# A three-layer mixer kernel: last four products in one block, second weight tiles split ahead, and the squares and decays of the delta-rule projections on GpSimd

**Profile.** One profiled execution on the slowest core, in us unless ns is written; L12 is line 12 of the kernel. 1 busy time (PEld: TensorE's weight loads), 2 busy tenths in 40 slices (PEclk: granted clock), 3 DMA queues, 4 the chain that ended last, 5 costly groups with the idle time before them and its releaser, 6 DMA issues. The chain is left out here.

```text
span 2831.2 us, 37621 instructions
## 1 busy us (share of the span) xinstructions
PE 2636.0 (93%) x15331; PEld 2220.0 (78%) x15331; DVE 1666.4 (59%) x2729; ACT 1007.4 (36%) x1392; POOL 55.4 (2%) x108
## 2 busy tenths in 40 slices
PE   7999888999999999899999999989888898989997
PEld 3888787888888888755579989866678886767786
DVE  4888774467677766443347657565655563444634
ACT  4226445332212232344343323246422222344532
POOL 0100000000000000000000000000000000000000
PEclk9999999999999999999999999999999998999999
DMA  6640002222343333210024434212200000221232
GB/s 236 193 151 16 23 8 75 97 83 90 118 143 112 97 104 96 86 34 15 1 97 127 158 125 127 97 60 67 85 16 16 16 8 17 88 71 64 72 106 76
DMA packets 61950, 231.62 MB, mean 82 GB/s; under 512 B 6865, under 2 KB 9553, under 8 KB 61138
## 3 DMA queue, kind: packets, MB, share of 16 engines
q1 hardware_dynamic: 46802, 174.68, 18.7%
q0 software_dynamic: 14976, 54.53, 6.1%
HBM read 227.08 MB, written 2.10 MB: 81 GB/s over the span
## 5 line engine op out<-in xcount | busy, mean ns | idle before, releaser
L378 DVE TENSOR_TENSOR w_lo<-w_raw,w_hi 128x1024 fp32r<-128x1024 f32 (+4 forms) x284 | 346.9, 1221 | 390.9 <-ACT w_hi L337 388.5
L337 ACT ACTIVATE w_hi<-w_raw 128x1024 fp32r<-128x1024 f32 (+4 forms) x284 | 297.7, 1048 | 224.0 <-PE late_acc L459 87.2
L459 PE MATMUL mid_acc<-mid_h_hi,w_hi 128*128 128x258 f32 x832 | 279.4, 336 | 1.5 <-DVE mid_od_fq L627 1.0
L459 PE MATMUL mid_acc<-mid_h_hi,w_lo 128*128 128x258 f32 x832 | 279.0, 335 | 0.0
L459 PE MATMUL mid_acc<-mid_h_lo,w_hi 128*128 128x258 f32 x832 | 277.1, 333 | 0.0
L459 PE MATMUL late_acc<-late_h_hi,w_hi 128*128 128x258 f32 x704 | 199.3, 283 | 0.0
L459 PE MATMUL late_acc<-late_h_hi,w_lo 128*128 128x258 f32 x704 | 198.4, 282 | 0.0
L459 PE MATMUL late_acc<-late_h_lo,w_hi 128*128 128x258 f32 x704 | 197.7, 281 | 0.0
L459 PEld LDWEIGHTS mid_acc<-mid_h_hi,w_hi 128*128 128x128 f32 x832 | 157.3, 189 | 19.3 <-issue 2.4
L459 PEld LDWEIGHTS mid_acc<-mid_h_lo,w_hi 128*128 128x128 f32 x832 | 157.5, 189 | 18.6 <-issue 1.2
L459 PEld LDWEIGHTS mid_acc<-mid_h_hi,w_lo 128*128 128x128 f32 x832 | 156.8, 188 | 16.1
(11 more groups left out here) (563 smaller groups left out, 6262.1 us busy)
## 6 DMA issues: line engine op xcount, KB each, us to landing
w_raw<-in_up SPq DMA_DIRECT2D x88, 512.0 KB, 3.5
mid_side_raw<-in_ada_t POOLq DMA_DIRECT2D x48, 512.0 KB, 3.8
w_raw<-in_down SPq DMA_DIRECT2D x32, 704.0 KB, 4.0
qvz_side_raw<-in_ada_t POOLq DMA_DIRECT2D x32, 512.0 KB, 3.8
w_raw<-in_dn_qkv SPq DMA_DIRECT2D x25, 512.0 KB, 3.3
late_side_raw<-in_ada_t POOLq DMA_DIRECT2D x24, 512.0 KB, 4.0
w_raw<-in_da SPq DMA_DIRECT2D x18, 512.0 KB, 3.2
w_raw<-in_ev_qvz SPq DMA_DIRECT2D x16, 512.0 KB, 3.6
```

Source lines behind the costliest of these rows:

```text
L337: nc.scalar.activation(K.whi[:, g % 2, 0:width], K.raw[:, g % 2, 0:width], ACT.Copy).then_inc(K.hi_done, 1)
L378: nc.vector.tensor_tensor(K.wlo[:, g % 2, 0:width], K.raw[:, g % 2, 0:width], K.whi[:, g % 2, 0:width].bitcast(F32), ALU.subtract).then_in ...
L459: last = nc.tensor.matmul(self.acc[i % len(self.acc)][:, at:at + width], left[:, j, cols], right[k][:, moving:moving + width], start=(k == ...
```

**Old kernel.**

| what | value |
|---|---|
| time, median of three | 2831.43 us |
| profiled execution / its span | 2832.98 / 2831.2 us |
| PE, DVE, ACT, POOL busy | 93%, 59%, 36%, 2% of the span |
| granted TensorE clock, mean of the run | 0.979 |
| granted clock, 1835 to 1903 us (start of dq) | 0.95 |
| granted clock, 1903.2 to 1933.2 us (four tiles of dq with norms) | 0.94 |
| granted clock, 2020.4 to 2042.2 us (last tiles of dq, no norms) | 1.00 |
| longest waits of TensorE in the tail: pb, po, pgb behind a block's end | 2.7, 1.8, 0.9 us |
| waits on w_lo elsewhere: late_acc (od_out), mid_acc | 2.7 us (one), 2.4 us (two) |

**Computes.**

```python
def second_block(x, c, norm_w, ada_w, ada_b, w_in, conv_w, a_log, dt_bias, dn_norm_w,
              w_proj_a, w_proj_b, w_out, final_norm_w):
        ...
        h = rms_norm_2(x, norm_w[l]) * (1.0 + scale[:, None]) + shift[:, None]
        proj = h @ w_in[l]
        (qa, ka, va, za, beta_in, a_in, qb, kb, vb, zb, ga, gb) = jnp.split(proj, split_points, axis=-1)

        qkv = causal_dwconv_silu(jnp.concatenate([qa, ka, va], axis=-1), conv_w[l])
        qa, ka, va = jnp.split(qkv, [DN_QK_WIDTH, 2 * DN_QK_WIDTH], axis=-1)
        q_dn = l2_normalize(qa.reshape(b, s, DN_HEADS, DN_DK))
        k_dn = l2_normalize(ka.reshape(b, s, DN_HEADS, DN_DK))
        ...
        g = -jnp.exp(a_log[l].astype(jnp.float32)) * jax.nn.softplus(
            a_in.astype(jnp.float32) + dt_bias[l].astype(jnp.float32))
        o_a = gated_delta_rule(q_dn, k_dn, v_dn, g, beta).astype(x.dtype)
        ...
        y_b = (o_b * w_g[..., None].astype(o_b.dtype)).reshape(b, s, ATTN_WIDTH) * jax.nn.silu(zb)
        y_b = y_b @ w_proj_b[l]

        merged = jax.nn.sigmoid(ga) * y_a + jax.nn.sigmoid(gb) * y_b
        x = x + gate[:, None] * (merged @ w_out[l])
    return rms_norm_2(x, final_norm_w)
```

**Modification.** In dq the squares and nine of the small operations on the decays go to GpSimd; VectorE keeps the shift, the fold, the maximum and the reciprocal. ScalarE's root of four tiles starts just after a weight split, a tile later than before, and the sums move to match. Three flows (`evg`, `ovb` and the last of the first block's feed-forward) split two weight tiles of their successors in place of one, with more filler matmuls behind two of them. The last four products share one block, two accumulators and a common order, each flow but the last splitting two tiles for the next.

```diff
                 f = Flow(K, c, "evg", A["ev_g"], H, DT, h_hi, h_lo, 0, TOK, copy_out(K, g, ACT.Silu), [],
-                         (A["ev_out"], DT))
+                         (A["ev_out"], DT), then=2)
...
-                        K.keep_busy(r.ps[H % 2][:, 0:P], 12)
+                        K.keep_busy(r.ps[H % 2][:, 0:P], 20)
...
-                         [], nxt, acc=acc, parts=T // P, after=after)
+                         [], nxt, acc=acc, parts=T // P, after=after, then=then)
...
             f3 = ByToken(K, c, "ovb", A["od_vb"], 2, 2, 3 * P, kv_hi, kv_lo, TOK,
                          lambda p, i: vt[:, p, i * 3 * P:(i + 1) * 3 * P], (A["od_out"], DT), acc, f2,
-                         (four_.done, 2))
+                         (four_.done, 2), then=2)
...
+                    K.keep_busy(ro.ps[:, 0:P], 8)
...
         ff = FeedForward(K, c, "f1", x, CTX, LAT, s0, A["up1"], A["down1"], col("conv_w1"), col("conv_b1"),
-                         [(CTX, TOK, mods(5, 0))], ((A["dn_qkv"], DT), 1), acc, oo, hid_hi, hid_lo, pairs, side,
+                         [(CTX, TOK, mods(5, 0))], ((A["dn_qkv"], DT), 2), acc, oo, hid_hi, hid_lo, pairs, side,
...
+
+    def root_times(self):
+
+        return [(i + 4) * DT + at for i in range(self.Q - 1, 16, self.Q) for at in (1.7, 12)]
+
+    def norm_pool(self, pool):
+        nc, silu_done = self.nc, self.flow.more[4]
         for i in range(16):
-            at = (i + 3) * DT
-            out += [at + 0.5, at + (8.3 if i % self.Q == 0 else 5.5 if i % self.Q == 1 else 3.5)]
-            if i % self.Q == self.Q - 1:
-                out += [at + 4.5, at + 6.5]
-        return out
+            pool.wait_ge(silu_done, i + 1)
+            if i >= 2:
+                pool.wait_ge(self.total, i - 1)
+            nc.gpsimd.tensor_tensor(self.sq[:, i % 2, :], self.dst[:, i, :], self.dst[:, i, :],
...
-                                     bias=self.K.eps[:, 0:1]).then_inc(self.logged, 1)
-                act.wait_ge(self.logged, i // Q + 1)
-                nc.scalar.activation(self.roots[:, :, :], self.roots[:, :, :], ACT.Exp,
-                                     scale=-0.5).then_inc(self.rooted, 1)
-                yield
-                yield
+        nc, Q = self.nc, self.Q
+        for b in range(16 // Q):
+            act.wait_ge(self.total, (b + 1) * Q)
+            if b:
+                act.wait_ge(self.normed, b)
+            self.K.log_and_exp()
+            nc.scalar.activation(self.roots[:, :, :], self.ps[:, :].rearrange("p (q t) -> p q t", q=Q), ACT.Ln,
+                                 bias=self.K.eps[:, 0:1]).then_inc(self.logged, 1)
+            act.wait_ge(self.logged, b + 1)
+            nc.scalar.activation(self.roots[:, :, :], self.roots[:, :, :], ACT.Exp, scale=-0.5).then_inc(self.rooted, 1)
+            yield
+            yield
 
     def norm_pe(self, pe):
         nc, Q = self.nc, self.Q
         for i in range(16):
-            yield
             pe.wait_ge(self.squared, i + 1)
...
-                yield
-                yield
 
     def norm_dve(self, dve):
         nc, Q = self.nc, self.Q
-        for i in range(16):
-            yield
-            yield
-            if i % Q == Q - 1:
-                yield
-                dve.wait_ge(self.rooted, i // Q + 1)
-                tiles = self.dst[:, i - Q + 1:i + 1, :]
-                nc.vector.tensor_tensor(tiles, tiles, self.roots[:, :, :], ALU.mult).then_inc(self.normed, 1)
-                yield
-
-    GATE_TIMES = (8.6, 10.6, 12.6, 16.6, 32.4, 36.4)
+        for b in range(16 // Q):
+            yield
+            dve.wait_ge(self.rooted, b + 1)
+            tiles = self.dst[:, b * Q:(b + 1) * Q, :]
+            nc.vector.tensor_tensor(tiles, tiles, self.roots[:, :, :], ALU.mult).then_inc(self.normed, 1)
+            yield
+
+    GATE_TIMES = (8.6, 13.6, 19.2, 26.6, 44.4, 48.4)
+
+    def gates_pool(self, pool):
+        nc, H, z, e_log, ab = self.nc, DN_HEADS, self.z, self.e_log, self.ab
+        pool.wait_ge(self.rate, 1)
+        nc.gpsimd.tensor_scalar(e_log[:, 1:2], e_log[:, 0:1], -1.0, None, ALU.mult).then_inc(self.neg_rate, 1)
+        pool.wait_ge(self.tail, 1)
+        nc.gpsimd.tensor_scalar(z[:, 2, :], z[:, 1, :], 1.0, None, ALU.add).then_inc(self.up, 1)
+        pool.wait_ge(self.up, 1)
+        nc.gpsimd.tensor_scalar(z[:, 3, :], z[:, 2, :], -1.0, None, ALU.add).then_inc(self.back, 1)
+        pool.wait_ge(self.back, 1)
+        nc.gpsimd.tensor_tensor(z[:, 3, :], z[:, 1, :], z[:, 3, :], ALU.subtract).then_inc(self.lost, 1)
+        pool.wait_ge(self.inv, 1)
+        pool.wait_ge(self.lost, 1)
+        nc.gpsimd.tensor_tensor(z[:, 3, :], z[:, 3, :], z[:, 4, :], ALU.mult).then_inc(self.kept, 1)
+        pool.wait_ge(self.pos, 1)
+        pool.wait_ge(self.kept, 1)
+        nc.gpsimd.tensor_tensor(z[:, 6, :], z[:, 6, :], z[:, 3, :], ALU.add).then_inc(self.soft, 1)
+        pool.wait_ge(self.soft, 1)
+        pool.wait_ge(self.ln_up, 1)
+        nc.gpsimd.tensor_tensor(z[:, 6, :], z[:, 6, :], z[:, 5, :], ALU.add).then_inc(self.summed, 1)
+        pool.wait_ge(self.neg_rate, 1)
+        pool.wait_ge(self.summed, 1)
+        nc.gpsimd.tensor_scalar(ab[0:H, :], z[:, 6, :], e_log[:, 1:2], None, ALU.mult).then_inc(self.g_done, 1)
 
...
-        dve.wait_ge(self.tail, 1)
-        nc.vector.tensor_scalar(z[:, 2, :], z[:, 1, :], 1.0, None, ALU.add).then_inc(self.up, 1)
...
-        dve.wait_ge(self.neg_rate, 1)
...
-        order = merged(even(p.flow.slots, 0, p.flow.slots), p.norm_times(), p.GATE_TIMES)
+        order = merged(even(p.flow.slots, 0, p.flow.slots), p.sum_times(), p.root_times(), p.GATE_TIMES)
...
+            @block.gpsimd
+            def _(pool):
+                p.gates_pool(pool)
+                p.norm_pool(pool)
+
...
-                weave(order, p.flow.dve(dve), p.norm_dve(dve), p.gates_dve(dve))
+                weave(order, p.flow.dve(dve), iter(()), p.norm_dve(dve), p.gates_dve(dve))
...
                 K.keep_busy(p.unread, 14)
...
@@ -3609,52 +3613,22 @@
...
+            m_hi, m_lo = (E.at(f"m_{part}", m * DT * LAT * 4, [P, DT, LAT], F32R) for m, part in ((1, "hi"), (2, "lo")))
+            prod, square = lse[:, 0:2, :], lse[:, 2:5, :]
...
+            def sigmoid(act, g, i):
                 act.wait_ge(g.mm_done, i + 1)
                 if i >= 2:
                     act.wait_ge(g.more[0], i - 1)
+                elif g is not g1:
+                    act.wait_ge(g1.more[0], DT - 1 + i)
                 g.took(nc.scalar.activation(sig[:, i % 2, :], g.out(i), ACT.Sigmoid), i)
...
 
             def lower(dve, g, i):
@@ -3675,10 +3651,44 @@
                 dve.wait_ge(in_upper, i + 1)
...
+            with ExitStack() as c:
+                w = Weighed(K, ob, lse, zb, b_hi, b_lo, qkv[:, 20:22, :], qkv[:, 22:24, :])
+                acc = [c.enter_context(nc.psum_tensor(f"tail_acc{j}", [P, LAT], F32)) for j in range(2)]
+                rms_ps = c.enter_context(nc.psum_tensor("tail_rms_ps", [P, 1024], F32))
+                g1 = Flow(K, c, "pga", A["gate_a"], DT, DT, h_hi, h_lo, 0, LAT, [(0, sigmoid)], [(0, gate_a)],
+                          (A["proj_b"], 6), "used", acc=acc, then=2)
+                g2 = Flow(K, c, "pb", A["proj_b"], DT, 6, b_hi, b_lo, 0, LAT, copy_out(K, yb, ACT.Copy), [],
+                          (A["gate_b"], DT), acc=acc, after=g1, then=2,
+                          ready=[[(w.lo_done, k // 2 + 1)] for k in range(6)])
+                g3 = Flow(K, c, "pgb", A["gate_b"], DT, DT, h_hi, h_lo, 0, LAT, [(0, sigmoid), (2, upper)],
+                          [(0, gate_b), (2, lower)], (A["w_out2"], DT), "used summed_up in_upper in_lower", acc=acc,
+                          after=g2, then=2)
+                g4 = Flow(K, c, "po", A["w_out2"], DT, DT, m_hi, m_lo, 0, LAT, [],
+                          add_gated(K, x, [(CTX, TOK, mods(2, 0))], CTX), None, rms_of=x, acc=acc, after=g3,
+                          square=square, rms_ps=rms_ps, ready=[[(g3.more[3], k + 1)] for k in range(DT)])
+
+                flows, begin, times = [g1, g2, g3, g4], 0.0, []
+                for f, tile in zip(flows, (5.6, 4.2, 5.6, 5.6)):
+                    times.append(even(f.slots, begin, begin + (f.n + 1) * tile))
+                    begin += f.n * tile
+                order = merged(even(w.slots, 0, 43), *times)
+                with K.block() as block:
+                    @block.sync
+                    def _(sp):
+                        for f in flows:
+                            weave([], f.sp(sp))
+
+                    @block.scalar
+                    def _(act):
+                        weave(order, w.act(act), *[f.act(act) for f in flows])
...
+                        weave(order, iter(()), *[f.pe(pe) for f in flows])
```

(72 more changed lines are left out.)

**Predicted.** TensorE was taken to bound both reworked stages, losing only waits for split weights and joints between blocks; 13 + 8 + 7 + 2 = 30 us saved, from 2831.4 to 2801 us, range 2790 to 2816.

**Outcome.** The edit hardly moved the run time (-0.35%).

The changed kernel takes 2820.52 us (median of 20 runs), the kernel before 2831.65 us (20 runs in the same comparison). The ratio is 0.9965, 95% interval 0.9952 to 0.9978, so the change saves about 10 us (6 to 14) where 30 were forecast. The profiled execution has a span of 2817.5 us, 13.7 less than the 2831.2 before; single executions of one kernel spread over some 20 us, so what follows compares stages inside the traces, of which each kernel has one. Of the twelve small operations on the decays eight, and not nine, run on GpSimd in the changed kernel.

What follows compares the result with a forecast made beforehand.

Steps and rivals of the forecast that it cites:

- The step that read one wait wrongly: Start of dq: the 5.3 us wait is the second weight tile split behind the norm; splitting it ahead removes it.
- The step that took the decays as removed: Start of dq: decays leave VectorE, where they push w_lo back; with the early weight split, 8 us saved.
- the way to a slower kernel: dq: GpSimd's squares slow VectorE's convolution or come late, 3 us per tile, 48 us, about 2849 us; slower: 0.04.
- The step that gave the next split a whole tile of slack: dq, sixteen normed tiles: root behind a split, squares on GpSimd; of about 15 us of losses, 13 us saved.
- the lower clock: dq, tiles with norms: a lower clock (0.94) follows each wait, part of the 4.5 us lost per four tiles.
- The tail and the joints: Last four products: joints between blocks cost about 8 us, of which 7 us are counted as saved.
- The two other early splits: They remove waits of 2.7 and about 1.9 us; more splits and filler give part back, 2 us net.

**Why the forecast of 30 us was wrong, and right in the tail.**

**The main cause.** The forecast was a gain of 30 us, 21 of them in the delta-rule projections (25 tiles on TensorE); that stage gave 2.7 us (185.5 to 182.8). The missing 18 us lie in three stretches: the first five pitches, counted at 8 us saved, grew by 3.15 us (11.2 missing); the next sixteen tiles, counted at 13, gained 6.5 (6.5 missing); the end of the stage grew by 0.7 us. The first two have a measured source each. The decay work still holds TensorE in the first tiles: the first five pitches took 41.84 us in the changed kernel and 29.92 us with nothing changed but the decays moved out of them, 11.9 us. And each root on ScalarE still holds the next weight split: a group of four tiles took 27.56 us with whole roots and 25.75 with roots 1.7 us shorter, about 1.8 us in each of three full groups, and 5 to 7 us over the stage if the fourth is like them. Together that is 17 to 19 us, the missing amount.

**The step that read one wait wrongly.** The forecast put the longest wait for `w_lo`, 5.3 us, down to the second weight tile being split behind the norm, and counted its removal by the earlier split. In the trace of the kernel before that wait ends at 1888.30 us, at the fourth tile, for which VectorE made `w_lo` at 1887.04 behind nine decay operations, among them a reciprocal of 3.33 us, and one convolution:

```profile
1877.88 3.33 DVE L2667 RECIPROCAL dq_z<-dq_z 8x512 f32<-8x512 f32 x1
...
1887.04 1.21 DVE L378 TENSOR_TENSOR w_lo<-w_raw,w_hi 128x1024 fp32r<-128x1024 f32 x1
...
1888.30 0.80 PE L459 MATMUL dq_acc<-s_h_hi,w_hi 128*128 128x512 f32 x1 [5.30 <-DVE w_lo L378]
```

The wait for the second tile was 0.45 us. With the early split it was gone, and the third tile waited 0.92 us where it had waited 0.15, so the early split gave TensorE nothing that can be seen. The first pitch did fall from 7.16 us to 5.44, but with the decays put back on VectorE and the early split kept it was 7.16 us again.

**The step that took the decays as removed.** The forecast counted 8 us for the early split and for decays off VectorE. The first five pitches grew by 3.15 us instead, 38.69 to 41.84. GpSimd takes 1.37 to 2.02 us for operations on 8 by 512 elements that VectorE did in 0.41 to 0.68; it ran them in order ahead of the squares; the first square began at 1889.42 us and TensorE waited 7.1 us for it. With the decays put back on VectorE the same pitches took 40.18 us, with a wait of 6.2 us for `w_lo`; with the first sum moved some one and a half tiles later they took 38.86 us, with a wait of 4.9 us. Each hold had another close behind it, and none was worth its own length. Moved to the last tiles the decays cost 13.6 us there, beside the last root, and the stage from the first copy to the last took 170.3 us in place of 168.6. The work needs ScalarE (with its table loads), VectorE and GpSimd in turn, and neither of the two places tried had room for it. The middle of the stage was not tried, nor were the squares ahead of the decays with the decays left in the first tiles.

**GpSimd beside VectorE.** The forecast named this only as the way to a slower kernel, with 48 us. The squares alone do little harm: 1.04 to 1.29 us each, and in full groups behind the first TensorE waits for none of them. But they are not free to VectorE: the multiplication of 2048 columns by the roots took 2.29 us before the change and 3.13 beside a square. The decay chain collides more: a `w_lo` of 1.22 us took 2.31 us from 1877.10, while GpSimd worked on two inputs from 1876.81 to 1878.33. The Trainium skill, SBUF — State Buffer, section "Who interferes with whom", says that a VectorE instruction with two SBUF inputs and a GpSimd instruction that reads SBUF contend, and that the port pair they share is an exclusive lock. This `w_lo` agrees, as the added 1.09 us is close to the 1.23 us by which GpSimd's operation outlasted its start. The one at 1887.92 agrees only in that it grew: 0.84 us were added, where GpSimd's operation outlasted its start by 1.52 us.

**The step that gave the next split a whole tile of slack.** The forecast counted 13 us for the sixteen tiles with roots; their stretch fell by 6.5 us (116.27 to 109.74), and part of that is that in the one trace of each kernel three groups of four tiles ran at a granted clock of 0.94 before and one after, at 1.6 us each. It had the order of ScalarE right but not its sum: from one `w_hi` to the next there are the split, a table load, the logarithm, the exponential, the table load back, a SiLU and a copy, 8.6 us, longer than a tile with its sum of 6.36 us. The convolution on VectorE then stands between that late copy and `w_lo`, and TensorE waits 1.9 us. Shortening the root by 1.7 us took the wait away. Putting the convolution behind the split did not help: it left 1.3 us of the wait, delayed the next copy, and the stretch took 110.61 us. Nor does the lower clock follow each wait, as the forecast had it: after two waits of 1.92 us in the changed kernel the granted clock of the next 5 us was 0.66 once and 1.00 the other time.

**The tail and the joints: right.** The forecast counted 7 us for the last four products in one block; they gave 8.8 us (190.8 to 182.0), and with that part alone on the kernel before, the tail was 182.0 us and the time 2823.93 us against 2832.84. That is the whole measured gain, within the intervals. Closed joints of 2.8 us (from the first to the second product) and 4.1 us (from the third to the fourth) are most of it. The two other early splits were counted at 2 us and gave 1.2 and 1.0 us by the traces, which is too little to tell from the spread of a run.

**What to carry to other kernels.**

Before a wait is counted as a gain, find its place in time and what stood ahead of its releaser on that engine; a total with a longest value says neither. Then ask for the second hold behind it: a wait taken from TensorE is worth only the distance to the next hold, here 3.0 of 7.1 us. Moving small operations to GpSimd moves them to an in-order queue too: look whether TensorE waits for something behind them. Joining blocks, by contrast, took the joints down to a plain tile here (4.22 and 5.50 us, where tiles take 4.08 and 5.44), with the next product's first two weight tiles already split.

**What the runs showed of the hardware that was not expected.**

- On 8 by 512 fp32 elements GpSimd needed, in the first tiles of the changed kernel, 1.48 to 2.02 us for a one-input operation and 1.37 to 1.59 us for a two-input one, against 0.41 to 0.47 and 0.62 to 0.68 us on VectorE; on 128 by 512 a square took 1.04 us, and 1.29 where it started while VectorE made `w_lo`. The small tile was no cheaper than the full one. Beside VectorE's multiplication of 2048 columns one two-input operation on 8 by 512 took 3.21 us (decays in the last tiles).
- VectorE's reciprocal of 8 by 512 took 3.33 us, as long as five to eight plain operations on the same tile.
- After the 7.1 us stop of TensorE its matmuls started 0.43 us apart until 1896.64 us, 5.7 us after it began again, where they start 0.23 us apart otherwise. The granted clock from 1890 to 1896 us was 0.50, the lower of its two levels (1.2 GHz). It was 0.88 over the head, against 1.00 with the decays away.
- The same wait of 1.92 us was followed by different clocks in one execution: 0.66 in the 5 us from 1929.40, 1.00 in the 5 us from 1958.57. A group of four tiles took 29.17 us with the fall and 27.58 without, so two traces of a kernel can differ by 1.6 us a group with no difference in the program.
